# The order of transposes, scores and values in the rounds of a paired attention

**Profile.** The page is one execution under the profiler, slowest core; times in us unless marked ns, Lnnn a source line. Parts: engine busy times, 40 slices in busy tenths (PEclk is TensorE's granted clock), DMA queues, the critical chain, the costliest instruction groups (busy, mean ns, idle before and its releaser), DMA issues.

```text
span 1478.1 us, 23893 instructions; the slowest of 8 cores (1469.2 to 1478.1 us)
## 1 busy us (share of the span) xinstructions
PE 1379.0 (93%) x9758; PEld 1315.9 (89%) x9758; DVE 501.6 (34%) x1337; ACT 438.5 (30%) x915; POOL 375.9 (25%) x172
## 2 busy tenths in 40 slices
PE   3799988999999999999999999999987889999996
PEld 3798987899997999999999999999976778799996
DVE  6446555352245261222211222222534323222211
ACT  7134433353333354222211222233223222221100
POOL 1122111238410347333344333344211000000000
PEclk9899998999999999999999999999999869899999
DMA  6221111326510236322222222122342125266664
GB/s 190 74 81 58 45 44 49 119 72 200 186 44 29 86 99 212 104 86 74 67 79 97 86 74 84 58 77 95 115 142 69 46 69 203 74 206 207 212 204 145
DMA packets 45771, 157.34 MB, mean 106 GB/s; under 512 B 5865, under 2 KB 9345, under 8 KB 44255
## 3 DMA queue, kind: packets, MB, share of 16 engines
q1 hardware_dynamic: 39104, 134.62, 28.3%
q10 hardware_dynamic: 6559, 21.20, 4.3%
HBM read 147.78 MB, written 8.05 MB: 105 GB/s over the span
## 4 chain that ended last, share of the span: by engine, by line
PE 83%; DVE 8%; DMA 3%; issue 2%; ACT 2%; POOL 1%; DVEq 0%; ACTq 0%; SPq 0%
PE psum L902 72%; DMA w_raw<-in_w 3%; PE psum L981 2%; PE psum L1003 1%; PE psum L959 1%; PE psum L1018 1%; PE psum L970 1%; POOL w_lo L851 1%; DVE ssum L1309 1%; PE psum L942 1%; DVE h_lo L1312 1%; DVE p_att L1522 1%; PE psum L1070 1%; DMA vt_dil<-in_vt_dil 1%; PE psum L1057 1%
## 5 line engine op out<-in xcount | busy, mean ns | idle before, releaser
L851 POOL TENSOR_TENSOR w_lo<-w_raw,w_hi 128x1024 fp32r<-128x1024 f32 (+1 forms) x162 | 375.0, 2318 | 770.9 <-ACT w_hi L1092 770.7
L902 PE MATMUL psum<-h_hi,w_hi 128*128 128x298 f32 (+2 forms) x1296 | 398.0, 307 | 12.9 <-DVE v_nat L1627 7.7
L902 PE MATMUL psum<-h_hi,w_lo 128*128 128x298 f32 (+2 forms) x1296 | 394.0, 304 | 0.0
L902 PE MATMUL psum<-h_lo,w_hi 128*128 128x298 f32 (+2 forms) x1296 | 393.9, 304 | 0.0
L902 PEld LDWEIGHTS psum<-h_hi,w_hi 128*128 128x128 f32 x1296 | 249.3, 192 | 15.0 <-DVE v_nat L1627 8.2
L902 PEld LDWEIGHTS psum<-h_lo,w_hi 128*128 128x128 f32 x1296 | 249.5, 193 | 0.2
L902 PEld LDWEIGHTS psum<-h_hi,w_lo 128*128 128x128 f32 x1296 | 249.6, 193 | 0.0
L1092 ACT ACTIVATE w_hi<-w_raw 128x1024 fp32r<-128x1024 f32 (+1 forms) x162 | 161.4, 999 | 164.6 <-PE psum L902 114.0
L902 PE MATMUL psum<-hq,w_raw 128*128 128x178 f32 x896 | 139.5, 315 | 2.7 <-DMA w_raw<-in_w 2.2
L902 PEld LDWEIGHTS psum<-hq,w_raw 128*128 128x128 f32 x896 | 135.6, 190 | 5.9 <-issue 3.3
L902 PE MATMUL psum<-hid_lo,w_hi 128*128 128x298 f32 x352 | 105.8, 301 | 0.0
(11 more groups left out here) (246 smaller groups left out, 1981.2 us busy)
## 6 DMA issues: line engine op xcount, KB each, us to landing
w_raw<-in_w SPq DMA_DIRECT2D x234, 512.0 KB, 3.8
xin<-in_x SPq DMA_DIRECT2D x8, 582.0 KB, 12.6
w_raw<-in_w SPq DMA_DIRECT2D x16, 192.0 KB, 2.3
w_raw<-in_w SPq DMA_DIRECT2D x8, 384.0 KB, 3.7
x<-in_x ACTq DMA_DIRECT2D x1, 2384.0 KB, 11.9
mem<-in_mem ACTq DMA_DIRECT2D x2, 1024.0 KB, 5.9
out_mk<-mk ACTq DMA_DIRECT2D x2, 1024.0 KB, 5.4
out_mv<-mv ACTq DMA_DIRECT2D x2, 1024.0 KB, 6.9
```

Of the source, the lines that this page charges most:

```text
L851: pool.tensor_tensor(buf["w_lo"][:, i % RING, 0:w], buf["w_raw"][:, n % RAW, 0:w], buf["w_hi"][:, i % RING, 0:w].bitcast(F32), ALU.subtrac ...
L902: mm = pe.matmul(out, buf[w][:, slot, c], x[:, kk, a:b], start=(kk == 0 and i == 0), stop=(kk == s.total - 1 and i == len(terms) - 1))
```

**Timings so far.**

| what | value |
| --- | --- |
| time, median of 3 runs | 1485.81 us |
| the profiled execution's own time | 1479.87 us |
| its span on the slowest core (core 0) | 1478.1 us |
| TensorE busy | 1379.0 us (93%) |
| VectorE busy | 501.6 us (34%) |
| ScalarE busy | 438.5 us (30%) |
| stretch 100 to 270 us (layer 0's rounds): TensorE busy, granted clock | 156.03 of 170 us, 0.93 |
| stretch 1090 to 1205 us (layer 1's rounds): TensorE busy, granted clock | 95.51 of 115 us, 0.83 |

**Reference program.**

```python
def attend(q, k, v, mask):
    s = jnp.einsum("...qhgd,...khd->...hgqk", qg, k) * (dh ** -0.5)
    s = jnp.where(mask[..., None, None, :, :], s, NEG_INF)
    lse = jax.nn.logsumexp(s, axis=-1)
    p = jnp.exp(s - lse[..., None])
    o = jnp.einsum("...hgqk,...khd->...qhgd", p, v)
...
for l in range(DEPTH):
    hp = rms_norm(xp, norm_mix[l])
    # even l: short conv | window attention with sinks; odd l: pooling | dilated attention
    xp = xp + op                      # op = W_out(mixer(W_in hp))
    xp = xp + cross_attn(rms_norm(xp, norm_ca[l]), mk, mv, w_ca_q[l], w_ca_o[l])
    xp = xp + swiglu(rms_norm(xp, norm_ffn[l]), w_ffn_in[l], w_ffn_out[l])
```

**Modification.** The steps of a round in `paired_attention` are put in another order. Since a round's values now follow the first transposes, the number of values that these have to see finished (`m`) is counted one higher from round 3 on.

```diff
         for r in range(pairs + 3):
+            before = made[r - 2] if 2 <= r <= pairs + 1 else None
+            if r < pairs:
+                made.append([self.scores(**jobs[2 * r]())])
+            if before:
+                before[0].m = before[1].m = self.mix + (r >= 3)
+                self.transposes(before[0])
+            if r < pairs:
+                made[r].append(self.scores(**jobs[2 * r + 1]()))
             if r >= 3:
                 self.values(*made[r - 3])
-            before = made[r - 2] if 2 <= r <= pairs + 1 else None
-            if before:
-                before[0].m = before[1].m = self.mix
-                self.transposes(before[0])
-            if r < pairs:
-                made.append([self.scores(**jobs[2 * r + i]()) for i in range(2)])
             if r == sample_at:
                 sample = self.sample_scores(kind, l)
             if before:
                 self.transposes(before[1])
```

**Effect.** The kernel now needs 3.3% more time.

| | before | after |
| --- | --- | --- |
| time, median of 4 runs | 1484.05 us (1481.12 to 1492.24) | 1534.80 us (1533.83 to 1538.74) |
| ratio, 95% interval | 1 | 1.0331 (1.0280 to 1.0381) |
| the profiled execution's own time | 1479.87 us | 1533.83 us |
| its span on the slowest core | 1478.1 us (core 0) | 1532.0 us (core 3) |

The account below looks back on a forecast made before the run. The prediction took TensorE to bound the kernel where the change acts. Its terms, 19 us for the rounds + 10 for convolutions - 3 for the sample's scores = 26 us of loss, gave 1512 us, range 1496 to 1530.

Parts of the forecast that it names:

- The copy of the first transposes would stand behind the peak and the exponentials: ScalarE in a round: its copy waits for VectorE's peak, the exponentials (2.65 us with the copy) and the values before.
- 0.9 us in each of 21 rounds, 19 us: TensorE's estimated wait, hand-overs included, in the 13 + 8 rounds that have both transposes.
- the first transposes, 0.5 us: TensorE work counted, with second scores and values (1.09 us), into 2.2 us done while the copy is delayed.
- Some 5 us behind each of three convolutions, 10 us net: First stage: TensorE waits while VectorE finishes convolutions before peaks; the third such round already had a 6.3 us wait.
- the 4.64 us of the prediction's row: Time of a convolution's taps alone on VectorE, which come before it can take the peak.
- The sample's scores would no longer wait 3.3 us: Gain set against the losses: the sample's scores stop waiting 3.3 us for a peak, counted as 3 us.
- The second scores at half of 1.26 us: TensorE's second scores taken as half of both jobs' 1.26 us, as work during the copy's delay.
- The strongest way to the other side: Peaks and exponentials start earlier, second transposes lose nothing, about 10 us of waits go: 1476 us; within 1% had 0.14.

**Why the time rose by 51 us and not by 26.**

The kernel became slower, 1534.80 us after 1484.05 where 1512 was forecast, because the new order of the list that all engines share put three things behind work that they did not need. Undone one on top of the other, they give back, in the rounds of one core, where the change had cost 52.4 us: 27.9 us when ScalarE copies the first transposes ahead of the exponentials and into a third buffer; 12.5 us more when TensorE issues the two heads' scores side by side; 20.7 us more when VectorE normalises before it takes the values' low part (what rounding left of them, for which it waits for ScalarE). With all three undone the kernel takes 0.998 times the time of before (0.993 to 1.003). The shares hold in this order of undoing; another order was not tried. On the three other cores of the same die the first share is 30.9 us and the second 8.5 to 10.8.

The sum, 61.1 us, is larger than the loss: with all three undone the rounds of that core are 8.7 us shorter than before, which the time of the whole does not resolve. That kernel keeps what is left of the new order, but it also has the third buffer and VectorE's other order, which the kernel before has not, so the 8.7 us cannot be put down to one of them.

The prediction, step by step:

- The copy of the first transposes would stand behind the peak and the exponentials, and behind the values that read its buffer, and TensorE would wait at the second transposes. Right, and the largest part. With the copy ahead of the exponentials alone, the long waits went (longest 6.9 to 1.0 us); with a third buffer alone, nothing measurable changed; with both, 27.9 us came back. The prediction had 26 us for this.
- 0.9 us in each of 21 rounds, 19 us. Right in size: the waits for the copy are 28.3 + 9.0 = 37.3 us, and without the three behind convolutions (6.9, 5.9 and 4.4 us, 17.2 in all) 20.1, in 18 rounds. But two wrong terms cancel in it, and that is luck. It counted the first transposes, 0.5 us, as work that hides the copy's delay; in the trace the first peak waits for them, as it writes where they read, and so they hide nothing (they end at 141.85 us, the peak starts at 142.13). And it counted the second scores at 0.63 us, which cover 1.17 us. From the end of the first transposes to the end of the values TensorE has 2.2 us to do, the same as the prediction's sum, and then waits 0.85 us.
- Some 5 us behind each of three convolutions, 10 us net. The waits were of that size, 17.2 us less the 6.6 us of waits that went, though the taps ahead of the longest took 2.73 us and not the 4.64 us of the prediction's row. Not in the sum was the clock: in the longest such wait it fell from 2.4 to 1.2 GHz and stayed there while TensorE took up its work. The granted clock of layer 0's rounds went from 0.94 to 0.91; with the copy's waits undone it is 0.95, and TensorE is busy there for 6.5 us less.
- The sample's scores would no longer wait 3.3 us. Right; that wait is gone.
- The second scores at half of 1.26 us is the term that failed. Two heads' scores ran side by side in 1.25 us; parted by transposes each takes 1.24 us. The prediction halved a time that two overlapping jobs had shared, and took the parting as free: its sum has nothing for it. It cost 12.5 us.
- VectorE's part of the new order was left out of the sum without a reason, and is the larger miss. The values' low part now stood between the second peak and the normalisations, and had to wait for ScalarE, which took the values only after the second exponentials. So normalisations came later, into the time of GpSimd's work on the next weights, and took 16 us more in all; fills (the projections at a round's end) then waited for VectorE to empty their banks. Putting the normalisations first gave back 20.7 us.

The strongest way to the other side was that scores issued first start the peaks earlier. In the ordinary rounds they could not: the first peak waits for the first transposes, and in layer 0 VectorE's peaks waited 38.9 us for transposes, 3.1 before. With the three costs undone they still wait 13.2 us. What differs in that kernel's rounds is something else: a wait of 6.3 us of the values for a copy is gone, and the granted clock in layer 0's rounds is 0.98, before 0.94.

**What to carry to other kernels.**

When all engines walk one list, moving a step moves it on every engine: ask of each engine separately what now stands before the work that another one waits for. Where two matmuls on different halves of the partitions overlap, as the scores do here, one alone takes the time of both, not half of it; keep them neighbours. An operation's time also depends on what runs beside it: a small one of VectorE's took 2.28 us instead of 0.16 when it slid under a long GpSimd operation.

**What the runs showed of the hardware.**

- The scores' matmuls with 64 rows, of two heads on the two halves of the partitions, overlap fully when issued side by side: 8 in 1.25 us, 4 alone in 1.24 us. Five transposes between them are enough to end that.
- A VectorE addition of 96x1 elements took 2.28 us instead of 0.16 while a GpSimd operation of 2.39 us ran, and ended with it.
- The granted clock fell to 0.50 in a wait of 6.9 us of TensorE and was still 0.50 when TensorE had been busy again for 3 us; in that stretch four transposes took 1.09 us instead of 0.63 to 0.66.
